# A recurrent mixer in one decoder layer: the output products of the state chain move to the off-diagonal corners of TensorE

### What is the reference?

```
def step(S, inp):
    r_t, w_t, k_t, v_t, a_t, b_t = inp
    Sa = jnp.einsum('bhij,bhj->bhi', S, a_t)
    S = S * w_t[:, :, None, :] + Sa[..., None] * b_t[:, :, None, :] + v_t[..., None] * k_t[:, :, None, :]
    return S, jnp.einsum('bhij,bhj->bhi', S, r_t)
```

### What does the change do?

The output product of head `h` is written to the partitions of the other head, `rows_of(1 - h)`, so that it uses the corner (h, 1 - h) of the array. The addition to `Y` brings it back: it becomes two operations of 64 partitions each, which read bank 1 on the partitions of the other head, and each raises `PV["Y"]` by one, so all waits for this semaphore count twice as far. `rows_of(c2)` is `slice(c2 * CH, (c2 + 1) * CH)`.

```
--- before.py
+++ after.py
@@ -836,7 +836,7 @@
                     pe.wait_ge(PV["UP"], 2 * (4 * p + jj - 1))
                     pe.wait_ge(PV["G"], 4 * p + jj - 1)
                 if jj == 0 and p:
-                    pe.wait_ge(PV["Y"], 2 * p)
+                    pe.wait_ge(PV["Y"], 4 * p)
                 if jj == 1:
                     pe.wait_ge(side_dve, summed(LEAD_UNITS + 2 * p - 1, "C12"))
                 for j in (2 * jj, 2 * jj + 1):
@@ -912,7 +912,7 @@
                 gap(p, g, 0)
                 pe.wait_ge(PV["Xf"], 2 * n + 1)
                 if n:
-                    pe.wait_ge(PV["Y"], n)
+                    pe.wait_ge(PV["Y"], 2 * n)
                     pe.wait_ge(PA["LY"], n)
                 if p + 1 == PAIRS and g == 0:
                     pe.wait_ge(side_dve, summed(LAST_WINDOW, "C12"))
@@ -994,7 +994,7 @@
                     mm.then_inc(PM["S"], 1)
                     for h in range(2):
                         rows = slice(h * CH, (h + 1) * CH)
-                        mm = pe.matmul(pp[rows, 1, c2 * 256 + j * CH:c2 * 256 + (j + 1) * CH], Sf[rows, c % 2, :], RH[rows, c2, j, :],
+                        mm = pe.matmul(pp[rows_of(1 - h), 1, c2 * 256 + j * CH:c2 * 256 + (j + 1) * CH], Sf[rows, c % 2, :], RH[rows, c2, j, :],
                                        start=True, stop=True)
                     if i + 1 == 2 * GJ:
                         mm.then_inc(PM["Y"], 1)
@@ -1054,7 +1054,7 @@
                     z0(p, 1)
                 for g in range(NG):
                     chunks(p, g)
-            pe.wait_ge(PV["Y"], 2 * PAIRS)
+            pe.wait_ge(PV["Y"], 4 * PAIRS)
             lora_g(PAIRS - 1, (0, 3))
             side(4)
             sum_var(PAIRS - 1, (5, 6))
@@ -1085,7 +1085,7 @@
 
             def shifted_k(p):
                 if p >= 2:
-                    act.wait_ge(PV["Y"], 2 * p - 2)
+                    act.wait_ge(PV["Y"], 4 * p - 4)
                 act.wait_ge(pair_dve, pair_added(p, "C12"))
                 act.activation(scr[:, 1:T], kx[:, 0:T - 1], ACT.Copy, scale=column(MU_K, p)).then_inc(PA["k"], 1)
 
@@ -1148,7 +1148,7 @@
                 act.activation(y_out[:, :], y_out[:, :], ACT.Sqrt).then_inc(PA["yroot"], 1)
 
             def ysquare(p):
-                act.wait_ge(PV["Y"], 2 * p + 2)
+                act.wait_ge(PV["Y"], 4 * p + 4)
                 if p:
                     act.wait_ge(y_stored, 16 * p)
                 crossed_square(y_out, Y, None, PA["yq"])
@@ -1243,7 +1243,7 @@
                 side_narrow(u, 4)
                 act.wait_ge(PM["LY"], n + 1)
                 if n:
-                    act.wait_ge(PV["Y"], n)
+                    act.wait_ge(PV["Y"], 2 * n)
                 if g == 0 and p + 1 < PAIRS:
                     act.wait_ge(PV["vadd"], p + 2)
                 act.activation(LY[:, :, :, :, :].rearrange("p c y j n -> p (c y j n)"), bank2(2), ACT.Copy).then_inc(PA["LY"], 1)
@@ -1652,8 +1652,9 @@
                     dve.wait_ge(PV["Yb"], p)
                     dve.wait_ge(PV["Yg"], 2 * p)
                 out = Y[:, g * HALF:(g + 1) * HALF].rearrange("p (j c t) -> p c j t", j=GJ, c=2)
-                dve.tensor_tensor(out, pp[:, 1, :].rearrange("p (c j t) -> p c j t", c=2, j=GJ), LY[:, :, 1, :, :],
-                                  ALU.add).then_inc(PV["Y"], 1)
+                outs = pp[:, 1, :].rearrange("p (c j t) -> p c j t", c=2, j=GJ)
+                for h in range(2):
+                    dve.tensor_tensor(out[rows_of(h)], outs[rows_of(1 - h)], LY[rows_of(h), :, 1, :, :], ALU.add).then_inc(PV["Y"], 1)
                 side_add(u, "C12")
 
             side_sums(0)
```

### What did one profiled run look like?

The page is one execution under the profiler, slowest core; times in us unless marked ns, Lnnn a source line. Parts: engine busy times, 40 slices in busy tenths (PEclk is TensorE's granted clock), DMA queues, the critical chain, the costliest instruction groups (busy, mean ns, idle before and its releaser), DMA issues. The chain is left out here.

```text
span 2572.3 us, 39070 instructions
## 1 busy us (share of the span) xinstructions
PE 2474.2 (96%) x16615; PEld 1341.8 (52%) x16615; DVE 1217.5 (47%) x1975; ACT 561.6 (22%) x935; POOL 97.1 (4%) x96
## 2 busy tenths in 40 slices
PE   9999999999999999999999999999998999999996
PEld 5644556454565454744446976544456444443342
DVE  4545665666575757564675634375335211111013
ACT  3222323223232313121021254321000000000002
POOL 1000000000000000000000000000000000000002
PEclk9999999999999999999999999999998999999998
DMA  4111212121212121122435632352444899999997
GB/s 150 51 36 39 64 47 68 43 68 47 68 43 64 33 78 34 59 66 68 156 91 150 250 105 92 103 185 86 138 164 164 303 389 427 427 428 388 427 428 303
DMA packets 215195, 407.24 MB, mean 158 GB/s; under 512 B 65010, under 2 KB 166892, under 8 KB 202732
## 3 DMA queue, kind: packets, MB, share of 16 engines
q1 hardware_dynamic: 187008, 334.33, 35.8%
q10 hardware_dynamic: 22396, 49.94, 5.2%
q0 software_dynamic: 5616, 20.45, 2.0%
HBM read 329.60 MB, written 68.78 MB: 155 GB/s over the span
## 5 line engine op out<-in xcount | busy, mean ns | idle before, releaser
L3164 PE MATMUL own_pp<-moe_ring,own_xT 128*128 128x512 f32 (+1 forms) x608 | 242.7, 599 | 2.6 <-DVE own_xT L3303 2.6
L3335 DVE COPY own_hidT<-own_pp 128x512 f32<-128x512 f32 x23 | 15.9, 692 | 291.5 <-PE own_pp L3173 291.5
L3164 PEld LDWEIGHTS own_pp<-moe_ring,own_xT 128*128 128x128 f32 (+1 forms) x608 | 94.2, 172 | 110.9 <-issue 107.4
L3187 PE MATMUL own_pp<-moe_ring,own_hidT 128*64 128x512 f32 (+1 forms) x384 | 127.1, 594 | 0.8 <-DVE own_hidT L3335 0.8
L730 PE MATMUL rwkv_pp<-mix_hT,rwkv_side_raw 128*128 128x512 f32 x240 | 115.6, 616 | 7.1 <-DMA rwkv_side_raw<-w_in 3.3
L2916 PE MATMUL out_pp<-moe_ring,mix_hT 128*128 128x512 f32 x256 | 114.4, 597 | 3.3 <-DVEq L173 3.3
L730 PE MATMUL rwkv_pp<-rwkv_TS,rwkv_side_sum 128*128 128x512 f32 x240 | 109.9, 601 | 6.1 <-DVE rwkv_side_zx L1411 6.1
L661 PE MATMUL rwkv_pp<-mix_hT,rwkv_wt_kv 128*128 128x512 f32 x256 | 113.3, 595 | 0.0
L730 PE MATMUL rwkv_pp<-rwkv_TS,rwkv_side_raw 128*128 128x512 f32 x240 | 110.6, 603 | 0.0
L1646 DVE TENSOR_TENSOR rwkv_Sf<-rwkv_pp,rwkv_LY 128x64 f32<-128x64 f32 x128 | 28.8, 225 | 160.7 <-PE rwkv_pp L993 160.7
L2272 PE MATMUL attn_pp<-att_yC,attn_wp 128*128 128x512 f32 x224 | 100.7, 597 | 0.0
(11 more groups left out here) (481 smaller groups left out, 4495.1 us busy)
## 6 DMA issues: line engine op xcount, KB each, us to landing
moe_ring<-moe_w SPq DMA_DIRECT2D x54, 2048.0 KB, 26.0
mix_yAB<-moe_w SPq DMA_DIRECT2D x18, 2048.0 KB, 25.7
mix_hT<-moe_w SPq DMA_DIRECT2D x16, 2048.0 KB, 26.7
rwkv_side_raw<-w_in SPq DMA_DIRECT2D x20, 1024.0 KB, 5.6
s_y<-mix_yAB SPq DMA_DIRECT2D x24, 512.0 KB, 11.3
moe_ring<-moe_w ACTq DMA_DIRECT2D x6, 2048.0 KB, 9.0
s_y<-own_yo ACTq DMA_DIRECT2D x23, 512.0 KB, 10.2
rwkv_wt_kv<-w_in SPq DMA_DIRECT2D x16, 512.0 KB, 4.1
```

Source lines behind the costliest of these rows:

```text
L3164: mm = pe.matmul(pp[at, bank, :], xT[n % 2][:, kt, at], weights(w, n, h)[0][:, kt, :], start=kt == 0, stop=kt == KT - 1)
L3187: mm = pe.matmul(pp[at, 6 + c, :], hidT[:, j, at], weights("w2", n, h)[0][:, j, c * HALF:(c + 1) * HALF], start=j == 0, stop=j == FF // P - 1)
L3335: dve.tensor_copy(hidT[:, :, :].rearrange("p k s -> p (k s)"), pp[:, 4, :]).then_inc(hidT_s, 1)
```

### How long did it take before?

| | |
|---|---|
| time, median of 3 runs | 2577.46 us (2575.2 to 2580.45) |
| the profiled execution | 2574.14 us, its span 2572.3 us |
| PE busy | 2474.2 us, 96% of the span |
| DVE busy | 1217.5 us, 47% |
| ACT busy | 561.6 us, 22% |
| granted TensorE clock | 0.986 of full speed on average |
| the eight pairs of the recurrent mixer | about 138 to 1235 us of the span |

### Faster or slower?

About level: a run takes 0.18% more time than it did.

The changed kernel takes 2582.67 us (median of 20 runs, 2576.97 to 2588.59), the kernel before 2578.61 (20 runs, 2573.38 to 2581.16): a ratio of 1.0018, 95% interval 1.0011 to 1.0024, some 3 to 6 us slower. The forecast was 2.4 us slower, and called that too little to be told from none. With 20 executions of each kernel it can be told from none, and the interval, 2.8 to 6.2 us, lies just above the 2.4. The time 2582.67 lies in the forecast's range, 2573.5 to 2587; the kernel before is itself 1.1 us above the 2577.5 that the forecast was added to.

A forecast was written before the change was run, and what follows sets the result against it. The prediction took PE as the limit in chunks with a side step and DVE in even chunks of first halves; -6.6 + 3.6 + 4.6 + 0.8 = +2.4 us on 2577.5 gave 2579.9 us, range 2573.5 to 2587.

The forecast's parts named there:

- The corners: Output products beside state products in the mixer chain: side product 0.09 us earlier in 73 chunks, 6.6 us less.
- The even chunks: First halves' chunks without a side step: three products in a row in the off-diagonal corners, taken as 0, at worst 2 us.
- The additions: Split addition to Y on DVE, both held: first starts 0.25 us after Sf's start, next operation after 1.68.
- Behind a first half: DVE's later C12 and C11 lengthen PE's wait for M6 by 0.51 us in pairs 0 to 6: 3.6 us more.
- Behind a second half: grams waits for both additions, starting 0.66 us later at seven changes of pair: 4.6 us more.
- The end: Behind the last pair lora_g waits for Y: 0.8 us more.
- The sum: All terms, -6.6 + 3.6 + 4.6 + 0.8: +2.4 us, called too little to tell from none.
- The clock: Rival, chance 0.10: granted clock falls behind each of the seven longer M6 waits, 7 x 1.7 = 12 us, 2591.9.
- more stretches of the pairs at the lower clock: Sign in the mixer's profile after the change that would show the forecast wrong; no size given.
- PE gains nothing: Rival, chance 0.10: the side product's start doesn't follow the output products, leaving only the additions' cost, +9.0 us, 2586.5.
- the additions overlap: Rival, chance 0.12: DVE does the split additions to Y at full-width pace, -6.6 + 4.9 = -1.7 us, 2575.8.

The follow-up runs named there:

- split_only: The changed kernel with the output products back in the state products' corners, the addition to Y still split: 2584.85 us against 2577.05 for the kernel before, ratio 1.0030.
- before_dup1: The kernel before plus one unused DVE reduction ahead of C11 of each second half, lengthening M6's wait: 2585.39 us against 2577.31, ratio 1.0026.
- corner_only: The changed kernel with the addition to Y left as one operation, so heads are swapped and the expert phase runs other work: 2614.06 us, ratio 1.0138 to the kernel before.
- before_dup2: The kernel before plus two unused DVE reductions ahead of C11 of each second half: 2592.81 us, ratio 1.0060.
- after_c11_turn: The changed kernel with C11 moved ahead of DVE's scalings and four transposes before the first grams at pair changes: 2565.78 us, ratio 0.9945 to the kernel before.
- after_c11_act: The changed kernel with C11 moved earlier and ACT copying head 1 from bank 1, DVE's second addition after C12: 2568.59 us, ratio 0.9963 to the kernel before.
- before_c11_turn: The kernel before with C11 moved earlier and four transposes before the first grams at pair changes: 2567.54 us against 2577.17, ratio 0.9966.
- before_c11: The kernel before with C11 of the second half moved ahead of two scaling operations in DVE's queue: 2568.47 us, ratio 0.9968.
- after_c11: The changed kernel with C11 of the second half moved ahead of two scaling operations in DVE's queue: 2567.79 us, ratio 0.9966 to the kernel before.
- after_c11_act2: The changed kernel with C11 moved earlier and ACT copying head 1 from bank 1, DVE's second addition before C12: 2562.31 us, ratio 0.9944 to the kernel before.

### Why was the prediction right, step by step?

*The corners:* right in mechanism. The side product followed the last pass by the same 0.15, as the rows of the even chunk said; the output products start 0.01 and not 0.03 behind the state products, so the chunk gained 0.10 instead of 0.09: -7.5 with pair 7's last chunk, where -6.6 was forecast. The even chunks lost nothing to three products in a row.

*The additions:* the pair of 64-partition rows was the right price. Start at 0.26 (forecast 0.25), next operation after 1.70 (1.68). Both cases of the rule in the section "Two Vector instructions with no wait between them" of the Trainium skill's page "VectorE: DVE Perf Modes" are now seen. That rule holds a Vector instruction back if it reads or writes from another quarter of the partitions than the one before. In the changed kernel both additions do, and both start late (0.26 behind `Sf`, and 1.70 for the two); in split_only the first starts where `Sf` did and is not held (0.14), the second is (the next operation 1.43 after the first).

*Behind a first half:* +0.53 (0.51), with M6 idle for 1.80 us (1.82), ended by C11. The forecast put the same wait in all seven pairs; two have a shorter one, 0.94 before and 1.57 and 1.58 after.

*Behind a second half:* the mis-sized term: +0.77 instead of +0.66, 5.4 us instead of 4.6. PE's products came 0.15 behind the second addition's end (283.51 + 0.69 = 284.20 to 284.35); I had taken the 0.06 between a state addition and its product. *The end:* +0.86, forecast 0.8; `lora_g` starts 0.76 later behind the last state addition, and its four products take 1.98 instead of 1.90.

*The sum* of the steps is +2.5 (forecast +2.4). That it came out so close is luck: the gain was 0.9 larger than forecast, the costs 1.0 larger, and the two cancel.

*The clock* was a rival at 0.10 on its own, in the sum it stood at nothing, and it is the likely rest. Here the forecast met one of its own signs of being wrong, more stretches of the pairs at the lower clock: the profile has two that the kernel before had not. The mechanism is shown: the wait of 1.8 us that the change makes is one behind which the clock can fall (once in seven in the changed kernel's profile, four times in before_dup1's). What it costs on average is only estimated: of 20 executions one has a profile, the excess of the measured +4.1 over +2.5 has an interval that holds 0.3 as well as 3.7 us, and the mean granted clocks say 1.7 at most, give or take 0.8. The forecast should have carried part of a fall as a term and not as a case of seven or none: it falls now and then, so the likeliest time was about one time 1.7 above the sum. No experiment keeps the waits and prevents the falls.

*PE gains nothing* and *the additions overlap* are out by the traces of corner_only and split_only. That faster kernels were near was not in the forecast; the view that held them was the 1.22 us wait for M6 in the earlier trace rows, which had nothing to do with the change.

### What carries over to other kernels?

A rearrangement that makes the bound engine quicker in a loop can be paid back at the loop's end if another engine's queue releases the next stage: price the operations behind the loop by the starts of like operations, the partition offsets included, and look for what else PE could do in that wait. Splitting this addition by partitions doubled its time (0.68 to 1.41), since each half still has 512 elements per partition; here it helped to give the second part to another engine. A wait on PE costs more than its length if the clock falls behind it, so where PE already waits, a small addition can cost more than its size: 15.5 us for 9.2 in before_dup2.

### What did the runs show of the hardware?

- In the kernel before, the products of line 883 started before output products that stand ahead of them in the program (second pass 235.39 against 235.48): products in different corners passed one another.
- The granted clock fell to 0.50 behind four of the five M6 waits of 1.81 us in before_dup1 and one of the five of 1.80 us in the changed kernel, behind four of the seven waits of 2.26 to 2.54 us in before_dup2, and behind none of those of 1.54 to 1.63 us (before_dup1, the changed kernel, split_only) or of 1.22 us (the kernel before, corner_only). The wait for a DMA at the last change of pair, 3.1 to 3.9 us, had a fall with it in eight profiles (the changed kernel, split_only, corner_only, both dup kernels, after_c11_turn, after_c11_act, before_c11_turn) and none in four (before, before_c11, after_c11, after_c11_act2). Behind the 2.55 us wait of the earlier trace rows it fell in ten of the twelve. One profile says little on how often it falls.
- The Vector operations that were held started 0.02 to 0.03 us after the end of the one before (and the additions to `Y` of the changed kernel); those that were not started 0.08 to 0.09 before it.
